# In a seven-product unit, ScalarE takes the sixth product's snapshot before the high half of the third group of weight sums

### What does this kernel compute?

```python
def swiglu(h, w_gate, w_up, w_down):
    return (jax.nn.silu(h @ w_gate) * (h @ w_up)) @ w_down

x = x + 0.5 * swiglu(rms_norm(x, ffn1_norm[l]), ffn1_gate[l], ffn1_up[l], ffn1_down[l])
x = x + hybrid_mixer(rms_norm(x, mix_norm[l]), ...)
x = x + 0.5 * swiglu(rms_norm(x, ffn2_norm[l]), ffn2_gate[l], ffn2_up[l], ffn2_down[l])
return rms_norm(x, final_norm)
```

### What does the change do?

In `unit` of ScalarE's program, the copy of the sixth product into `snap` (with its waits for that product and for VectorE's use of the last snapshot) is taken before the copy of GC (with its waits for the third product of the unit before and for T4) instead of after it. The wait for the third product stays bound to a preceding unit. Nothing else is changed.

```diff
                     take(0, i, b, A_BANK, m1_done, c11_added)
                     if prev:
                         silu(*prev)
+                    take(1, i, b, A_BANK, m6_done, c12_done)
+                    if prev:
                         act.wait_ge(m3_done, v + FAST * f)
                     act.wait_ge(t4_ready, v + (FAST * f + 1))
                     act.activation(sum_hi[:, GC, :], raw_u[:, b, :].rearrange("p (a c) -> p a c", a=2), ACT.Copy)\
                         .then_inc(gc_hi, 1)
-                    take(1, i, b, A_BANK, m6_done, c12_done)
                     if not (isinstance(i, int) and v == FAST - 1):
                         ga(*((i, 1) if b == 0 else (i + 1, 0)))
```

### Where does the old version spend its time?

One profiled execution on the slowest core, in us unless ns is written; L12 is line 12 of the kernel. 1 busy time (PEld: TensorE's weight loads), 2 busy tenths in 40 slices (PEclk: granted clock), 3 DMA queues, 4 the chain that ended last, 5 costly groups with the idle time before them and its releaser, 6 DMA issues.

```text
span 979.5 us, 16544 instructions
## 1 busy us (share of the span) xinstructions
PE 950.7 (97%) x6294; PEld 848.4 (87%) x6294; DVE 676.8 (69%) x944; ACT 433.4 (44%) x684; POOL 361.2 (37%) x253
## 2 busy tenths in 40 slices
PE   9999999999999999899989999999999999999997
PEld 8789999998888888677879788888999999888887
DVE  6599999987534373676576874459999999753444
ACT  7555454555522222654432323354555555543331
POOL 0766767671011152001230004377676767000001
PEclk9999999999999999999998999999999999999999
DMA  6323333332232334122211122232323232222222
GB/s 205 132 84 109 106 116 98 115 99 79 96 98 96 97 104 143 51 74 76 78 30 61 44 86 86 89 124 88 125 91 128 86 128 86 77 90 92 97 96 87
DMA packets 31102, 94.22 MB, mean 96 GB/s; under 512 B 4465, under 2 KB 7713, under 8 KB 31057
## 3 DMA queue, kind: packets, MB, share of 16 engines
q1 hardware_dynamic: 28976, 90.26, 28.4%
q0 software_dynamic: 1648, 3.07, 1.3%
q10 hardware_dynamic: 432, 0.28, 0.1%
HBM read 90.38 MB, written 2.42 MB: 95 GB/s over the span
## 4 chain that ended last, share of the span: by engine, by line
PE 78%; DVE 8%; ACT 4%; issue 2%; POOL 2%; DVEq 0%; POOLq 0%; ACTq 0%
PE ps L571 25%; PE ps L573 24%; PE ps L572 24%; DVE w_lo L1474 2%; ACT w_hi L1095 1%; PE ps L838 1%; POOL e_dec L553 1%; DVE s_lo L1525 1%; PE ps L859 1%; DVE h_lo L1621 1%; ACT h L1103 1%; PE ps L920 0%; PE ps L848 0%; DVE a_comp L1827 0%; PE ps L953 0%
## 5 line engine op out<-in xcount | busy, mean ns | idle before, releaser
L1474 DVE TENSOR_TENSOR w_lo<-raw,w_hi 128x1024 fp32r<-128x1024 f32 (+2 forms) x128 | 190.5, 1488 | 163.2 <-ACT w_hi L1095 163.1
L1095 ACT ACTIVATE w_hi<-raw 128x1024 fp32r<-128x1024 f32 (+2 forms) x128 | 131.2, 1025 | 189.6 <-PE ps L573 189.2
L571 PE MATMUL ps<-xg_hi,w_hi 128*128 128x256 f32 (+1 forms) x528 | 178.9, 339 | 4.8 <-DVE w_lo L1474 2.4
L572 PE MATMUL ps<-xg_lo,w_hi 128*128 128x256 f32 (+1 forms) x528 | 175.6, 332 | 0.0
L573 PE MATMUL ps<-xg_hi,w_lo 128*128 128x256 f32 (+1 forms) x528 | 175.6, 332 | 0.0
L571 PE MATMUL ps<-s_hi,sum_hi 128*128 128x256 f32 x576 | 159.8, 277 | 1.8 <-ACT snap L1190 1.8
L572 PE MATMUL ps<-s_lo,sum_hi 128*128 128x256 f32 x576 | 159.3, 277 | 0.0
L573 PE MATMUL ps<-s_hi,sum_lo 128*128 128x256 f32 x576 | 159.1, 276 | 0.0
L572 PE MATMUL ps<-h_lo,w_hi 128*128 128x512 f32 x330 | 128.4, 389 | 0.0
L571 PEld LDWEIGHTS ps<-xg_hi,w_hi 128*128 128x128 f32 x528 | 100.2, 190 | 23.9 <-issue 14.0
L571 PEld LDWEIGHTS ps<-s_hi,sum_hi 128*128 128x128 f32 x576 | 108.3, 188 | 2.5 <-issue 2.5
(11 more groups left out here) (255 smaller groups left out, 1908.3 us busy)
## 6 DMA issues: line engine op xcount, KB each, us to landing
raw<-up_w SPq DMA_DIRECT2D x50, 512.0 KB, 4.2
raw<-down_w SPq DMA_DIRECT2D x38, 512.0 KB, 3.2
raw_u<-up_w SPq DMA_DIRECT2D x36, 512.0 KB, 3.3
raw<-t_w SPq DMA_DIRECT2D x15, 512.0 KB, 3.3
raw<-out_w SPq DMA_DIRECT2D x8, 512.0 KB, 3.2
raw<-nat_w SPq DMA_DIRECT2D x4, 576.0 KB, 3.8
x<-xT SPq DMA_DIRECT2D x8, 256.0 KB, 4.8
out<-x SPq DMA_DIRECT2D x8, 256.0 KB, 2.2
```

The lines of the kernel that those rows point to most:

```text
L571: pe.matmul(out_ap, a[0], b[0], start=first, stop=False, skip_group_check=resumed)
L572: pe.matmul(out_ap, a[0], b[1], start=False, stop=False, skip_group_check=resumed)
L1095: act.activation(dst, raw[:, slot(s), 0:w], ACT.Copy).then_inc(hi_ready, 1)
L1474: dve.tensor_tensor(lo, raw[:, slot(s), 0:w], hi, ALU.subtract).then_inc(lo_ready, 1)
```

### How fast was the old version?

| | before |
|---|---|
| median of 3 runs (lowest to highest) | 980.24 us (978.61 to 980.79) |
| the profiled execution's own time, and its span | 981.48 us, 979.5 us |
| granted TensorE clock, mean | 0.993 of full speed |
| busy: TensorE, VectorE, ScalarE, GpSimd | 950.7, 676.8, 433.4, 361.2 us |
| share of the chain of waits on TensorE, VectorE, ScalarE | 78%, 8%, 4% |
| units, both feed-forward halves | 36 |
| from one silu of ScalarE to the next, between 120.97 and 130.66 us | 9.69 us |

### Faster or slower?

Run time went up by 0.66%.

The changed kernel takes 987.26 us (median of 7 runs, 985.33 to 990.76), against 980.75 us for the kernel before, run beside it (7 runs, 978.61 to 983.42). The ratio is 1.0066, with a 95% interval of 1.0051 to 1.008: slower by 6.5 us. The profiled execution took 985.33 us.

The account below looks back on a forecast made before the run. TensorE was taken to set the pace in the seven-product units, with VectorE hardly freer. A loss of 0.22 us over 34 units, 7.5 us less 1.6 us, about 6 us, gave 986 us, between 979.3 and 999.

Parts of the forecast that it names:

- TensorE sets the pace and VectorE is hardly freer: Seven-product units: TensorE runs matmuls with one 1.0 us snapshot wait; VectorE's only gap in about 9.7 us is 0.60 us.
- The snapshot would start a quarter of a microsecond sooner: Sixth product's snapshot could start near 122.2 instead of 122.46 us; the seventh product, which did not wait for it, gains nothing.
- The low half would start 1.0 us later: VectorE's low half of the third group starts 1.0 us after 122.59; paid in full by 34 units, 34 us.
- Much of that comes back: Fewer VectorE collisions with GpSimd (a subtraction takes 1.21 us or 2.32 us), so a unit loses only 0.2 to 0.4 us.
- About 0.2 us a unit over 34 units, less 0.8 us of slack in each half: Units' total loss: 0.22 us over 34 units, 7.5 us less 1.6 us hidden ahead of the seventh product, about 6 us.
- The strongest way to no loss: VectorE recovers 1.0 us in each unit, TensorE never waits, its 1.0 us snapshot wait goes: 979.5 us; no separate chance given.

### Why was the prediction right?

The prediction forecast 986 us and a slower kernel; the kernel takes 987.26 us. The main cause: the change closes a ring between ScalarE and VectorE that is longer than TensorE's unit, for a VectorE without slack. The sixth product's snapshot waits until VectorE has subtracted with the last one; moved ahead of the high half of the third group, it makes that high half wait too; VectorE's low half follows the high half; and VectorE's work of one unit then comes round late to the next subtraction. The delay that VectorE cannot make good is handed to TensorE, whose seventh product waits for the snapshot. With a second snapshot buffer, so that this wait goes, the changed kernel takes 982.12 us, 1.0012 of the kernel before (0.9994 to 1.0029) instead of 1.0066 (1.0051 to 1.008); the kernel without the change takes 982.24 us with that buffer. With VectorE's last multiplication of a unit halved, so that it has slack (the second half of the tokens is then left ungated), the kernels with and without the change take 979.59 and 979.75 us. The prediction had the links of this chain, and that VectorE's delay ends in TensorE's seventh product; it did not say that they close to a ring.

Point by point:

- **TensorE sets the pace and VectorE is hardly freer.** Right. Halving that one VectorE instruction does next to nothing for the kernel before (979.75 us, ratio 0.9988, interval 0.9969 to 1.0007) and takes away the whole loss of the changed one.
- **The snapshot would start a quarter of a microsecond sooner, and the seventh product would gain nothing by it.** The second part was right. The first was read from a unit in which VectorE was not yet late, and it holds in such units only. In the two stretches of units (84 to 232 and 695 to 843 us) 17 of 29 snapshots of the sixth product begin within 0.3 us of that product's end, and 12 begin 0.9 to 1.5 us behind it; before, all began within 0.6 us. VectorE's subtraction ends the wait for 20 of these snapshots over the whole kernel. TensorE's waits for snapshots ahead of the products on sums of activations went from 1.8 to 4.6 us over the kernel. The seventh product's first matmul at 134.00 us, behind the snapshot that ended at 133.85 us, is one.
- **The low half would start 1.0 us later.** Right, by 0.9 us: VectorE's gaps ahead of it sum to 50.8 us in 33 units of the changed kernel, 1.54 us each, against 20.7 us in 34 units before, 0.61 us each.
- **Much of that comes back, since VectorE and GpSimd collide less.** Right, and the size can be read. In the two stretches of 148 us VectorE was busy 135.84 and 136.42 us before, and 125.70 and 125.35 us after (rows below), for 152 instructions in each before and 150 after. A unit has ten of them, so VectorE was busy for 8.96 us a unit before and 8.37 us after: 0.6 us came back. Of the 30 splits of the next weights in these stretches, 24 took about 2.3 us before and 11 after, the others about 1.21 us. Before, VectorE also waited for TensorE, 1.7 us in 4 waits from 84 to 232 us, or about 0.1 us a unit; after, the third group's high half is all that it waits for there, so VectorE and no longer TensorE sets the pace. What is left of 0.9 less 0.6 and 0.1 is 0.2 us a unit, and the rows show it: from silu to silu two units took 19.4 to 19.5 us before (120.97, 140.38, 159.90) and take 19.9 us after (121.44, 141.33, 161.25).
- **About 0.2 us a unit over 34 units, less 0.8 us of slack in each half: 6 us.** Right in its result. TensorE's stretch of units became longer by 2.7 and 3.0 us in the two halves. The first wait inside the units beyond those of before came in the fifth unit of either half, at 103.96 and at 715.37 us, which fits a slack of 0.8 us used up at 0.2 us a unit. The choice of 0.22 us was in part luck: the prediction gave 0.2 to 0.4 us a unit and took its value from no row, and 0.4 us would have given 992 us by the same sum.
- **The strongest way to no loss, with the collisions giving back the whole 1.0 us and the one wait of 1.0 us gone.** It did not happen. The collisions gave back about 0.6 of 0.9 us, and the early wait stayed (1.00 us at 84.10 us before, 1.10 us at 83.52 us after): there the snapshot had waited for the high half, and now waits 0.47 us for VectorE's subtraction. (The sum of this way, 980.24 less 1.0 us, gives 979.2 us and not 979.5 us.)

This is what the two stretches look like, first two rows before and last two after (us, then busy time and instructions of each engine, granted clock, share of the DMA engines, GB/s); the granted clock of TensorE is 1.00, its upper level of 2.4 GHz, in all four, so the clock has no part in the loss inside the units:

```profile
84.00:232.00 148.00, 147.90 (x1272) 147.90 (x1272) 135.84 (x152) 76.48 (x120) 100.31 (x58) 1.00 0.34 109
695.00:843.00 148.00, 147.81 (x1272) 147.62 (x1271) 136.42 (x152) 75.89 (x121) 100.63 (x57) 1.00 0.33 106
...
84.00:232.00 148.00, 146.45 (x1250) 145.62 (x1250) 125.70 (x150) 74.55 (x120) 90.73 (x58) 1.00 0.33 107
695.00:843.00 148.00, 145.91 (x1241) 144.93 (x1242) 125.35 (x150) 74.58 (x120) 88.60 (x58) 1.00 0.30 103
```

The collisions themselves show in the rows. GpSimd's sum that began at 129.18 us ended at 130.52 us, and VectorE's split that began at 129.30 us lasted until 131.60 us: 1.08 us behind the sum's end, near the 1.21 us that it takes alone. The Trainium skill's page "SBUF — State Buffer", section "Summary: rules for kernel authors", says that where a VectorE instruction has two inputs in SBUF and a GpSimd instruction reads SBUF, the one that issues second is blocked until the first has finished. The trace agrees, with these numbers. In the other order GpSimd pays: its sum that began at 119.48 us, 0.01 us behind a split of VectorE, took 2.35 us instead of 1.34 us. VectorE's subtractions that have one input in PSUM (128x256) took 0.41 us throughout.

What is still open: with two snapshot buffers the loss is gone by the medians (982.12 us with the change, 982.24 us without it), but in the one profile of each 1.64 us are left between TensorE's marks. Its rows give a reason, a shorter ring over silu, snapshot and high half: TensorE's units lie 9.87 us apart there, against 9.76 us before the change. No run without that ring was made, so how much it costs over many runs is not shown. Nor did a run hold the collisions with GpSimd fixed. They can't be the loss themselves, since VectorE was busier with two buffers (133.10 us from 84 to 232 us) than in the changed kernel (125.70 us), and that kernel was faster.

### What carries over to other kernels?

In an engine that works in program order, moving an instruction forward moves its waits too: everything behind it inherits them. Before such a move, follow each wait back, and if it comes from an engine that itself waits for what is now behind, the move has closed a ring, whose length has to be compared with the pace of the slowest engine. Here a second buffer for the datum that is waited for took most of the loss away, and slack on the engine in the ring took all of it, while neither was worth anything clear of the noise without the change.

### What did the runs show of the hardware?

Later work of one engine made the work of two engines shorter: with VectorE and GpSimd shifted against each other, VectorE's busy time in the same stretches fell from 272.3 to 251.1 us (304 and 300 instructions) and GpSimd's from 201.0 to 179.3 us (115 and 116). Blocked time is shown as duration and not as a wait (a 128x1024 subtraction at 1.21, 1.40, 1.94 or 2.30 us, one 128x512 multiplication at 0.68 or 1.78 us), so a smaller busy time here stood beside a slower kernel. The delay of 0.9 us a unit on VectorE came through to TensorE as 0.2 us mainly for this reason.
